# Causal attention over fixed key blocks: all four blocks against only those up to the query block

**Profiler page.** The page is one execution under the profiler, slowest core; times in us unless marked ns, Lnnn a source line. Parts: engine busy times, 40 slices in busy tenths (PEclk is TensorE's granted clock), DMA queues, the critical chain, the costliest instruction groups (busy, mean ns, idle before and its releaser), DMA issues.

```text
span 3150.1 us, 31791 instructions
## 1 busy us (share of the span) xinstructions
PE 2666.5 (85%) x9136; PEld 1454.0 (46%) x9136; DVE 2222.2 (71%) x5841; ACT 1235.5 (39%) x3735; POOL 1242.9 (39%) x1071
## 2 busy tenths in 40 slices
PE   7669898898978989789887898889898898987777
PEld 6535454454535545355453454445454454532222
DVE  5498756978479765797659875698756977477544
ACT  3134434354333533335333453334433354333333
POOL 1033443334433444333443344334443334434774
PEclk9779999999989999899998999989998999989999
DMA  6289999999999999999999999989999999999998
GB/s 243 76 318 417 401 419 392 382 407 403 420 386 372 413 402 402 412 381 407 412 420 357 403 402 420 415 344 421 402 419 391 381 405 392 407 369 382 420 420 369
DMA packets 170272, 1212.98 MB, mean 385 GB/s; under 512 B 20592, under 2 KB 20592, under 8 KB 24688
## 3 DMA queue, kind: packets, MB, share of 16 engines
q0 software_dynamic: 147456, 1073.81, 84.3%
q1 hardware_dynamic: 22640, 137.15, 10.8%
HBM read 1208.78 MB, written 2.10 MB: 384 GB/s over the span
## 4 chain that ended last, share of the span: by engine, by line
PE 41%; DVE 32%; DMA 14%; issue 6%; ACT 4%; POOL 3%; DVEq 0%; SPq 0%; POOLq 0%; ACTq 0%
PE acc L980 26%; DMA ring<-uv,eidx 13%; DVE ring L1484 10%; PE ps L776 6%; PE ps L784 4%; DVE arena L1395 4%; POOL ring L530 3%; DVE arena L1388 3%; DVE big L1401 2%; DVE mix L1310 1%; DVE big L1450 1%; DVE arena L1452 1%; DVE big L1448 1%; PE ps L865 1%; PE ps L851 1%
## 5 line engine op out<-in xcount | busy, mean ns | idle before, releaser
L980 PE MATMUL acc<-ring,diag 128*128 128x512 f32 x4096 | 1962.8, 631 | 366.5 <-ACT diag L730 365.9
L530 POOL DMA_INDIRECT ring<-uv,eidx x1024 | 1234.0, 1205 | 1884.8 <-PE acc L980 1525.2
L1484 DVE CUSTOM_DVE_ANT_0 ring<-xp,ring 128x1024 f32<-128x1024 f32 x1024 | 1221.6, 1224 | 641.2 <-DMA ring<-uv,eidx 634.3
L980 PEld LDWEIGHTS acc<-ring,diag 128*128 128x128 f32 x4096 | 797.1, 201 | 1432.3 <-issue 870.0
L722 ACT ACTIVATE gel<-dots 128x1 f32<-128x1 f32 x1024 | 205.1, 200 | 1074.8 <-DVE dots L1484 1074.3
L730 ACT ACTIVATE diag<-ident,acts 128x128 f32<-128x128 f32 x1024 | 411.2, 402 | 69.5 <-PE acc L980 37.2
L724 ACT ACTIVATE acts<-gel,gates 128x1 f32<-128x1 f32 x1024 | 301.6, 295 | 33.2
L776 PE MATMUL ps<-wr,xT 128*128 128x256 f32 (+3 forms) x1536 | 298.9, 349 | 10.5 <-ACT xT L571 5.8
L776 PEld LDWEIGHTS ps<-wr,xT 128*128 128x128 f32 x1536 | 259.7, 193 | 62.6 <-issue 23.9
L784 PEld LDWEIGHTS ps<-xT,wr 128*128 128x128 f32 x1280 | 151.5, 196 | 25.0 <-issue 15.2
L784 PE MATMUL ps<-xT,wr 128*128 128x128 f32 x1280 | 153.5, 279 | 9.0 <-ACT xT L571 5.8
(11 more groups left out here) (254 smaller groups left out, 1369.7 us busy)
## 6 DMA issues: line engine op xcount, KB each, us to landing
wr<-w_all SPq DMA_DIRECT2D x96, 1024.0 KB, 9.1
ring<-uv,eidx POOLq DMA_INDIRECT x1024, 11.4
wr<-w_all SPq DMA_DIRECT2D x8, 1056.0 KB, 12.5
wr<-w_all SPq DMA_DIRECT2D x16, 512.0 KB, 7.8
wr<-w_all SPq DMA_DIRECT2D x8, 640.0 KB, 8.1
kept<-w_all SPq DMA_DIRECT2D x4, 1024.0 KB, 28.0
pmat<-mats SPq DMA_DIRECT2D x2, 1408.0 KB, 15.8
prow<-rows SPq DMA_DIRECT2D x2, 1252.0 KB, 12.3
```

The lines of the kernel that those rows point to most:

```text
L530: nc.gpsimd.indirect_dma_start(out=ring[:, s * 2 * D:(s + 1) * 2 * D], out_offset=None, in_=uv[:, :], in_offset=bass.IndirectOffsetOnAxis( ...
L980: last = T.matmul(acc[:, n * 512:(n + 1) * 512], diag[:, d * P:(d + 1) * P], ring[:, a:a + 512], start=False, stop=False, skip_group_check ...
L1484: V_.tensor_tensor_reduce(out=u_row, in0=xp[:, :], in1=u_row, scale=1.0, scalar=0.0, op0=ALU.mult, op1=ALU.add, accum_out=dots[:, s:s + 1] ...
```

**Starting point.**

| what | before |
|---|---|
| median of three runs | 3152.22 us |
| profiled execution, its own time | 3151.83 us |
| its span in the profile | 3150.1 us |
| TensorE busy (matmul) | 2666.5 us, 85% |
| VectorE busy | 2222.2 us, 71% |
| ScalarE busy | 1235.5 us, 39% |
| moved by DMA | 1212.98 MB, mean 385 GB/s |
| of it by the queue of the gathers | 1073.81 MB, 84.3% of the engines' span |
| mean granted TensorE clock | 0.943 of full speed |

**Task.**

```python
nb = s // Q_BLOCK                         # 512 // 128 = 4
qb = jnp.moveaxis(q.reshape(bsz, GROUP_HEADS, nb, Q_BLOCK, MLA_QK), 2, 0)
key_pos = jnp.arange(s)
def block(args):
    qi, start = args
    sc = jnp.einsum('bhqd,bhkd->bhqk', qi, k).astype(jnp.float32) * scale
    qpos = start + jnp.arange(Q_BLOCK)
    sc = jnp.where(key_pos[None, :] <= qpos[:, None], sc, -jnp.inf)
    p = jax.nn.softmax(sc, axis=-1).astype(v.dtype)
    return jnp.einsum('bhqk,bhkd->bhqd', p, v)
```

**Modification.** A function `past(u)` gives the number of key blocks up to and with the unit's own: 1, 2, 3, 4 in each layer. The mask, the score matmuls, the masked maximum, the exponential, the transposes of the probabilities, their copies out of PSUM, and the products with V go over `past(u)` blocks of 128 keys instead of 4. Over the 8 units that is 20 blocks for each head instead of 32. The pieces keep their places in the schedule, and the semaphores their counts. The diff also writes `u != 0` for `u is not 0` and the like, which is the same test.

```diff
+def past(u):
+
+    return u % BLOCKS + 1
...
             def exp_scores(u):
                 act.wait_ge(mx_ready, nth(u, 1, 1))
                 for hd in range(HEADS):
-                    sc.activation(big[:, hd * SEQ:(hd + 1) * SEQ], big[:, hd * SEQ:(hd + 1) * SEQ], ACT.Exp,
+                    sc.activation(big[:, hd * SEQ:hd * SEQ + past(u) * P], big[:, hd * SEQ:hd * SEQ + past(u) * P], ACT.Exp,
                                   bias=mx[:, hd:hd + 1], scale=float(QK ** -0.5),
                                   accum_out=psum_p[:, hd:hd + 1]).then_inc(P_ready, 1)
...
-                    sc.activation(big[:, hd * SEQ:(hd + 1) * SEQ], bank(2 + hd), ACT.Copy).then_inc(PT_ready, 1)
+                    sc.activation(big[:, hd * SEQ:hd * SEQ + past(u) * P], bank(2 + hd, 0, past(u) * P), ACT.Copy).then_inc(PT_ready, 1)
...
+                n = past(u) * P
                 for hd in range(HEADS):
-                    last = T.matmul(bank(2 + hd), qT[:, hd * P:(hd + 1) * P], KT[:, hd * SEQ:(hd + 1) * SEQ],
+                    last = T.matmul(bank(2 + hd, 0, n), qT[:, hd * P:(hd + 1) * P], KT[:, hd * SEQ:hd * SEQ + n],
                                     start=True, stop=True)
...
-                    for k in range(BLOCKS):
+                    for k in range(past(u)):
                         last = T.transpose(bank(2 + hd, k * P, (k + 1) * P),
                                            big[:, hd * SEQ + k * P:hd * SEQ + (k + 1) * P], ident[:, :])
...
-                    for k in range(BLOCKS):
+                    for k in range(past(u)):
                         last = T.matmul(bank(1, hd * HD, (hd + 1) * HD),
                                         big[:, hd * SEQ + k * P:hd * SEQ + (k + 1) * P],
                                         V[:, k * GW + hd * HD:k * GW + (hd + 1) * HD],
-                                        start=(k == 0), stop=(k == BLOCKS - 1))
+                                        start=(k == 0), stop=(k == past(u) - 1))
...
-                for b in range(BLOCKS):
+                for b in range(past(u)):
                     last = V_.tensor_scalar(mask[:, b * P:(b + 1) * P], key_no[:, :], float(b * P),
                                             qpos[:, ds(u, 1)], ALU.add, ALU.is_gt)
                 link(u, last)
-                link(u, V_.tensor_scalar(mask[:, :], mask[:, :], -1e30, None, ALU.mult))
+                link(u, V_.tensor_scalar(mask[:, 0:past(u) * P], mask[:, 0:past(u) * P], -1e30, None, ALU.mult))
...
+                n = past(u) * P
                 for hd in range(HEADS):
-                    last = V_.tensor_tensor_reduce(out=big[:, hd * SEQ:(hd + 1) * SEQ], in0=bank(2 + hd), in1=mask[:, :],
+                    last = V_.tensor_tensor_reduce(out=big[:, hd * SEQ:hd * SEQ + n], in0=bank(2 + hd, 0, n),
+                                                   in1=mask[:, 0:n],
                                                    scale=1.0, scalar=LOWEST, op0=ALU.add, op1=ALU.max,
                                                    accum_out=mx[:, hd:hd + 1])
```

More of the change, by code:

```diff
@@ L449, in load_weights @@
                 for c in range(first, end):
-                    if u is not 0 or c >= WSLOTS:
+                    if u != 0 or c >= WSLOTS:
                         sp.wait_ge(chunk_done, nth(u, NW, c + 1 - WSLOTS))
@@ L539, in later_indices @@
             def later_indices(u):
-                if u is not 0:
+                if u != 0:
                     pool.wait_ge(eidx_ready, nth(u - 1, 2, 2))
@@ L799, in in_Q @@
             def in_Q(u):
-                if u is 0:
+                if u == 0:
                     pe.wait_ge(tables, 3)
@@ L991, in close @@
             def close(u):
-                if u is not UNITS + 1:
+                if u != UNITS + 1:
                     pe.wait_ge(x_done, u)
```

**Forecast.** Unit 0 was taken as bound by its attention chain, units 1 to 7 by gathers at 421 GB/s. Savings of 7.5 us and 5 us, together 12 us off 3152, gave 3140 us, range 3127 to 3147 us.

**After the run.** About level: a run takes 0.27% less time than it did.

Over 20 runs each, the changed kernel takes 3141.9 us (median; 3132.73 to 3149.45) and the kernel before 3147.83 us (3144.89 to 3161.24). The ratio is 0.9973, 95% interval 0.9963 to 0.9984: 8.5 us faster, between 5.0 and 11.6 us.

The account below looks back on a forecast made before the run.

Parts of the forecast that it names:

- both mechanisms: Unit 0's attention, on the chain end to end, gets shorter; units 1, 2, 4, 5, 6 win back stalls behind attention.
- Unit 0, forecast 7.5 us: Unit 0's attention, on the chain of waits with nothing gathered yet: leaving out three of four key blocks saves 7.5 us.
- all 2.6 us saved in the scores: Unit 0's scores on TensorE, 3.71 us before: nearly the proportional share, 2.6 us, is saved.
- The other steps: Unit 0: masked maximum and exponentials save about half, 1.3 and 1.4 us; products with V save 2.7 us.
- a copy coming into view: Unit 0, last head's copy out of PSUM, hidden behind the products before: comes into view, costing about 0.5 us.
- unit 0's gain reach the end whole: After unit 0: everything behind waits for TensorE or what follows from it, so all 7.5 us should reach the end.
- Units 1 to 7, forecast 5 us: Attention beside gathers: units 3 and 7 save nothing, units 1, 2, 4, 5 and 6 perhaps 1 us each, 5 us.
- the dip to 383 GB/s behind attention: Just behind attention, rate falls from 421 GB/s: about 1.8 us lost in that slice, which earlier TensorE work partly wins back.
- The rival reading: Units 1 to 7 alone shortened: TensorE, on the chain there, limits, so 8 to 19 us less; no chance given.
- The forecast way to a slower kernel: TensorE clock at 0.91 for 60 us in five units: about 6 us each, about 3170 us; slower by over 0.2%: 0.02.

**Why the prediction was right, and which of its terms were off.**

The kernel works through 8 units, 2 layers times 4 blocks of 128 tokens. Unit 0's mixer part, with its attention, runs before anything is gathered; the attention of units 1 to 7 runs beside the gathers of the unit before. The forecast was 3140 us, 12 us less, from two terms: 7.5 us in unit 0, and 5 us won back from the stalls behind attention in units 1, 2, 4, 5 and 6. Measured were 3141.9 us and a ratio of 0.9973 (0.9963 to 0.9984), which is 8.5 us less. The direction and both mechanisms held; both terms were somewhat too large at the point estimates. That 3141.9 lies only 2 us from 3140 is partly luck: the forecast took 12 us off the 3152.22 us of the first three runs of the kernel before, and its twenty runs gave 3147.83 us.

**The main cause.** Around attention in units 1 to 7 the kernel is limited by its gathers, so of the work left out there only a small part comes through. With only unit 0's attention shortened the kernel took 4.4 us less (1.6 to 7.2), with only the other units' shortened 3.8 us less (0.9 to 6.6). The latter leaves out about 19.6 us of TensorE work. That the transfers take back the difference is shown from both sides: with units 1 to 7 cut to one key block each, which spares TensorE about 46 us, the kernel gained only 5.7 us (2.2 to 8.8), and VectorE sat idle for landings of gathers for 680.6 us instead of 634.3 us, 46.3 us more. With gathers of half the bytes the very same change was worth 26.9 us (3005.95 to 2979.08 us), and that idle time did not grow (348.0 to 345.7 us).

**A rival, the clock.** The granted clock fell too, and in one trace the matmuls that add the gathered rows, the same in number, took 1979.2 us with one key block in units 1 to 7 and 1962.8 us before. It isn't what takes the work back: over all timed runs the mean clock fell from 0.9394 to 0.9354 there, where 5.7 us were gained of 46, and from 0.9437 to 0.9390 between the two kernels with light gathers, where 26.9 us were gained. What the fall costs in time was not measured by itself.

**Unit 0, forecast 7.5 us.** The stretch from scores to output fell from 14.03 to 7.14 us, 6.9 us. One step was mis-sized: that all 2.6 us saved in the scores would be felt. The scores fell by 2.5 us, but the masked maximum came only 1.0 us earlier, since VectorE had convolution and mLSTM pieces ahead of it in its own order. The gap of 0.91 us ahead of the maximum in the trace before was the sign: the saving could be no more than that gap, up to jitter. The other steps came out as forecast or a little better (1.6 us at the maximum, forecast 1.4; 1.6 us from exponential to products, forecast 1.3 less 0.5 for a copy coming into view; 2.7 us at the products, forecast 2.7). The last head's copy didn't come into view: it ended at 63.6 us, and the products, which had begun at 63.1 us, 0.3 us after the last exponential, ran on without a gap.

**From unit 0 to the end.** The forecast had unit 0's gain reach the end whole. The traces have the second unit begin 5.3 us (whole change) and 6.0 us (unit 0 alone) earlier, less than 6.9 us in part because in these executions attention itself began 1.0 and 0.6 us later. The timed gain of unit 0 alone is 4.4 us, with an interval that holds both but not the forecast 7.5 us. In its trace the lead at the first gathered row beside units 1 to 7 swings between 2.4 and 6.4 us. Whether a part was lost on the way stays open.

**Units 1 to 7, forecast 5 us.** The reading was that at 421 GB/s nothing can be gained, and that only the dip to 383 GB/s behind attention leaves room. (421 GB/s was called the most seen anywhere; other stretches of 20 us in the same trace reach 424.) After the change the rate in that dip is 419 GB/s, and the rows just behind attention are taken up 1 to 5 us further ahead than those at the unit's start; but then VectorE waits for gathers, 11.9 us instead of 7.1 us in the 70 us around unit 4's attention, and most of the lead is gone half a unit later. What stays is 3.8 us for five units, forecast 5, with an interval (0.9 to 6.6) that holds it. The rival reading, that TensorE limits since it is busy throughout and stands on the chain with its products of 3.52 us, would have given 8 to 19 us for these units. It fails: that chain names the last releaser, and the next one, a gather, was close behind it. With VectorE's wait for TensorE cut from 6.6 to 2.7 us, landings of 12.9 and 17.3 us stand on the chain.

**The forecast way to a slower kernel**, a lower granted clock with less TensorE work, is seen in small: over all timed runs 0.9366 on average (20 runs) instead of 0.9394 (29 runs), and in the profiled executions 0.83 instead of 0.91 at 1480 to 1500 us, where TensorE did 16.11 us of work instead of 17.83. 0.91 and 0.83 are means over a slice of two levels, 1.2 and 2.4 GHz. It is not free: in that slice sixteen matmuls on the chain took 9.60 us, where sixteen at the full clock take 6.87 us. But the time of the whole kernel did not rise.

**What to carry to other kernels.**

Leaving out masked work pays where that work ends a wait: first take the rate of the transfers in each stretch, and where it is at the highest that the trace shows (some 420 GB/s here), expect only what the next dip below it can hold, however busy the engine on the chain is. On a chain across engines a shortened step brings about as much as the idle time that the next engine shows ahead of it (0.91 us here, of 2.5 us saved), as long as that engine's own work ahead of it stays. And a saving that a trace shows at one point must be followed for half a period, as it can be given back.

**What the runs showed of the hardware.**

**What a shorter instruction saves.** The groups by shape of the kernel after (count, busy us, mean ns of one):

```profile
L648 ACT ACTIVATE big<-big,mx 128x512 f32<-128x512 f32 x8 | 5.7, 710 | 2.1 <-DVE mx L1170 2.1
...
L648 ACT ACTIVATE big<-big,mx 128x384 f32<-128x384 f32 x8 | 4.8, 603 | 0.0
...
L648 ACT ACTIVATE big<-big,mx 128x256 f32<-128x256 f32 x8 | 4.0, 496 | 0.0
...
L648 ACT ACTIVATE big<-big,mx 128x128 f32<-128x128 f32 x8 | 3.1, 390 | 0.8 <-DVE mx L1170 0.8
```

Each 128 columns cost ScalarE's exponential 107 ns on top of a fixed 283 ns, so a quarter of the columns takes 55% of the time. On VectorE the masked maximum took 687, 553 and 419 ns at 512, 384 and 256 columns, 134 ns for each 128 on 151 ns. The Trainium skill ("VectorE: DVE Perf Modes", section "The TRN2 errata — SBUF-src ops pay a fixed extra latency per instruction") gives ScalarE 224 cycles plus one for each element, at 1.2 GHz; the 107 ns for 128 columns agree, while the fixed part measured here, with the running sum that this exponential also gives, is 283 ns instead of 187 ns, and the measurement decides.

**Half the bytes are not half the time.** The gathers of a launch move 131072 packets, one for each row. In the trace of the kernel before, a packet of 8 KB took 0.323 us on its DMA engine on average, and with 4 KB rows and all four key blocks a packet took 0.200 us, 62% of the time for half the bytes. The medians are 0.313 and 0.159 us, so the packet in the middle did take half the time, and longer ones raise the mean. The queue of the gathers, which kept the 16 engines at 84.3% of a span of 3150.1 us, still kept them at 54.8% of 3004.1 us with light gathers.
